# Layout of a streamed weight tensor in HBM: each transfer's 128 rows side by side, in place of one long run for each partition

**Trace summary.** How to read it: one execution, slowest core, us unless ns; L and a number is a source line. 1 busy time by engine, 2 the same in 40 slices (tenths; PEclk the granted TensorE clock), 3 DMA queues, 4 the chain that set the end, 5 groups by cost and what they waited for, 6 DMA issues and landing times.

```text
span 1436.0 us, 9842 instructions; the slowest of 8 cores (1428.6 to 1436.0 us)
## 1 busy us (share of the span) xinstructions
PE 1016.1 (71%) x4600; PEld 367.8 (26%) x4600; DVE 191.1 (13%) x250; ACT 60.5 (4%) x113; POOL 0.5 (0%) x6
## 2 busy tenths in 40 slices
PE   4889999987767776766777776666757754544554
PEld 3445455332222222222222222222214310111111
DVE  6340000621000000001005004022050100000000
ACT  3000000221000000000000000000000000000000
POOL 0000000000000000000000000000000000000000
PEclk9778888799988889889888888987776677766766
DMA  9999999999999999999999999999999999999996
GB/s 297 337 339 343 343 341 344 341 343 339 348 345 343 347 346 348 342 345 344 345 347 346 343 345 345 347 341 344 350 337 340 350 345 342 345 348 346 342 348 229
DMA packets 19376, 488.25 MB, mean 340 GB/s; under 512 B 2436, under 2 KB 2564, under 8 KB 4232
## 3 DMA queue, kind: packets, MB, share of 16 engines
q1 hardware_dynamic: 18432, 486.29, 98.2%
q10 hardware_dynamic: 904, 1.34, 0.3%
HBM read 487.10 MB, written 0.52 MB: 340 GB/s over the span
## 4 chain that ended last, share of the span: by engine, by line
DMA 69%; PE 30%; SPq 1%; ACT 0%; issue 0%; DVE 0%; ACTq 0%
DMA raw<-w_stream 69%; PE ps L345 24%; PE ps L447 2%; PE ps L449 1%; PE ps L450 1%; PE ps L466 1%; SPq L299 0%; SPq L303 0%; PE ps L387 0%; PE ps L400 0%; ACT logits L856 0%; PE ps L413 0%; PE ps L429 0%; ACT L856 0%; PE ps L414 0%
## 5 line engine op out<-in xcount | busy, mean ns | idle before, releaser
L345 PE MATMUL ps<-raw,own 128*64 128x512 f32 (+1 forms) x2304 | 580.5, 744 | 225.7 <-DMA raw<-w_stream 223.3
L345 PEld LDWEIGHTS ps<-raw,own 128*64 128x64 f32 (+1 forms) x2304 | 169.0, 158 | 606.6 <-issue 401.3
L345 PE MATMUL ps<-raw,work 128*64 128x512 f32 x800 | 210.8, 685 | 73.1 <-DMA raw<-w_stream 73.1
L345 PE MATMUL ps<-raw,q 128*32 128x512 f32 x512 | 93.0, 891 | 93.5 <-DMA raw<-w_stream 93.5
L345 PEld LDWEIGHTS ps<-raw,work 128*64 128x64 f32 x800 | 65.6, 156 | 210.1 <-issue 152.2
L345 PEld LDWEIGHTS ps<-raw,q 128*32 128x32 f32 x512 | 20.8, 155 | 164.0 <-DMA raw<-w_stream 97.8
L742 DVE SCALAR_TENSOR_TENSOR work<-ps,root,work 128x512 f32<-128x512 f32 x4 | 3.0, 750 | 284.4 <-ACT work L898 284.4
L753 DVE TENSOR_TENSOR work<-work,cols 128x3968 f32<-128x3968 f32 x8 | 34.3, 4292 | 43.3 <-ACT work L804 43.1
L447 PE MATMUL ps<-work,raw 128*128 128x208 f32 x128 | 34.4, 400 | 4.0 <-DMA raw<-w_stream 4.0
L755 DVE TENSOR_REDUCE work<-work 128x128 f32<-128x3968 f32 x8 | 34.3, 4286 | 0.3
L447 PEld LDWEIGHTS ps<-work,raw 128*128 128x128 f32 x128 | 27.5, 226 | 15.3 <-issue 10.1
(11 more groups left out here) (115 smaller groups left out, 276.8 us busy)
## 6 DMA issues: line engine op xcount, KB each, us to landing
raw<-w_stream SPq DMA_DIRECT2D x114, 4096.0 KB, 27.9
raw<-w_stream SPq DMA_DIRECT2D x4, 1024.0 KB, 27.2
work<-x_t SPq DMA_DIRECT2D x8, 416.0 KB, 11.9
cols<-cols_in ACTq DMA_DIRECT2D x1, 568.0 KB, 19.5
out_t<-bias SPq DMA_DIRECT2D x2, 256.0 KB, 2.2
mats<-mats_in ACTq DMA_DIRECT2D x1, 256.0 KB, 11.9
cols<-cols_in ACTq DMA_DIRECT2D x1, 256.0 KB, 13.1
oh<-one_hot ACTq DMA_DIRECT2D x1, 198.5 KB, 6.2
```

What stands on the lines that cost most here:

```text
L345: mm = nc.tensor.matmul(ps[rows * s:rows * s + rows, bank, :], stationary(kb, s), w, start=kb == 0 and onto is None, stop=kb == k_blocks - 1)
```

**Old kernel.**

- median of 3 runs: 1438.68 us (1437.24 to 1439.08)
- profiled execution, its own time: 1437.78 us
- its span, slowest core (core 7): 1436.0 us
- spans of the 8 cores: 1428.6 to 1436.0 us
- PE busy: 1016.1 us (71%)
- DVE busy, ACT busy: 191.1 us, 60.5 us
- moved by DMA: 488.25 MB, mean 340 GB/s
- mean granted clock, die 0 and die 1: 0.845 and 0.809

**Task.**

```python
# layer 0
z = rms_norm(h) @ w_in_ab                  # 4096 x 8704
q, k, v, gate_a, u_b, gate_b = split(z)
y_a = window_attention(q, k, v, rel_bias, sinks) * silu(gate_a)
y_b = multiscale_pool(u_b, w_pool, pool_scale) * silu(gate_b)
h = h + concat(y_a, y_b) @ w_out_ab        # 4096 x 4096
# layer 1
z = rms_norm(h) @ w_in_c                   # 4096 x 12288
val, glu_gate, gate_c = split(z, 3)
y_c = conformer_conv(val, glu_gate, ...) * silu(gate_c)
h = h + y_c @ w_out_c                      # 4096 x 4096
out = rms_norm(h)[16:]
```

**Patch.** The array that the host lays out is a flat one: for each transfer in turn, the 128 partitions' rows stand one behind the other. A row has 4 chunks (32 KB), or one chunk (8 KB) in the four last transfers. So a large transfer reads one piece of 4 MB from HBM. Before, its 128 rows of 32 KB began 460 x 8 KB = 3.77 MB apart. The number, size and order of the transfers, their place in SBUF, the waits and all the computation are the same.

```diff
@@ SyncE, in build
                 sp.dma_start(raw[:, c % RING:c % RING + n, :].rearrange("p n w -> p (n w)"),
-                             wstream[:, c:c + n, :].rearrange("p n w -> p (n w)")).then_inc(raw_full[c % RING], 16)
+                             wstream[P * CH * c:P * CH * (c + n)].rearrange("(p w) -> p w", p=P)).then_inc(raw_full[c % RING], 16)
@@ on the host, in kernel
-    wstream = np.stack([parts[name][NCH[name] * k + j] for name, k, j in streamed()], 1)
+    blocks = [parts[name][NCH[name] * k + j] for name, k, j in streamed()]
+    wstream = np.concatenate([np.stack(blocks[c:c + n], 1).reshape(-1) for c, n in transfers()])
```

**Outcome.** New time over old: 1.0026, so close to no change.

The changed kernel took 1440.64 us, the median of 20 runs (1437.83 to 1443.8). The kernel before took 1436.92 us, also over 20 runs (1435.06 to 1439.08). The ratio is 1.0026, with a 95% interval of 1.0020 to 1.0033. The kernel became slower by about 3.7 us. The two ranges overlap, so a single run of each could not show it; 20 of each do.

A forecast was written before the change was run, and what follows sets the result against it. The prediction took the weight stream, at 344 to 345 GB/s, to bound the kernel. Its sum was 1438.7 - 0 for the rate, less a microsecond or so for the start, giving 1437 us, range 1412 to 1447 us.

The forecast's parts named there:

- the likeliest case: Whole kernel: no change that can be measured, 1437 us; chance 0.44 for within 0.2%.
- the least likely case: Whole kernel: slower by over 0.2%, chance 0.20.
- The sum: Whole kernel's time: 1438.7 - 0, less a microsecond or so for the start.
- the weight stream bounds the kernel: Weight stream: chain 69% DMA, queue always holding work, 344 to 345 GB/s however busy TensorE is.
- the change touches only addresses: Weight stream's packets: no byte, packet, wait or instruction is removed; only the addresses they read from move.
- one per cent of rate is worth 14 us: Whole weight stream: 486.29 MB at 345 GB/s are 1410 us, so 1% of rate is 14 us.
- The rate argues for a limit that doesn't look at addresses: Weight stream: an even 344 to 346 GB/s points to the DMA engines or their path; then nothing moves.
- the term of 0 for the change of rate: Weight stream: no time gained or lost through rate if the DMA engines or their path are the limit.
- a better served piece of 4 MB may gain 1 to 2%: Weight stream, if shared HBM sets the rate: 4 MB in one piece served better, 1411 to 1425 us.
- the start takes off a microsecond or so: Start of the kernel: a microsecond or so less, subtracted from 1438.7 us.
- The strongest way to the other side: Engines' reads 32 KB apart meet in the same memory parts: rate falls 1% to 342 GB/s, 1453 us.

**Why the prediction was wrong.**

It forecast 1437 us and, as the likeliest case, no change that can be measured (chance 0.44 for within 0.2%, 0.20 for slower). Measured were 1440.64 against 1436.92 us, slower by 0.26% with an interval that begins at 0.20%. The time lies in the range of 1412 to 1447 us, but the rise, which it took for the least likely case, came. The sum started from 1438.68 us, the median of the first three runs of the kernel before; the median of 20 is 1436.92 us. That 1437 us agrees with this second number is luck.

- **That the weight stream bounds the kernel, and that the change touches only addresses: right.** The packets are the same 18432 with the same 486.29 MB, DMA share is 1.00 throughout, and the difference is found in how fast the same packets were served.
- **That one per cent of rate is worth 14 us: right.** The loss is 0.9% of rate for 300 us and 0.5% for 250 us, and the balance of bytes gives 3.2 of the 4.2 us by which the mean span of the profiled execution grew.
- **"The rate argues for a limit that doesn't look at addresses": this step failed, and with it the term of 0 for the change of rate in the sum.** It took the evenness of 344 to 346 GB/s over stages and cores, with DMA share at 1.00, as a sign that the DMA engines or their path are the limit. The changed kernel on one core alone ran at 431 GB/s and took 1149.62 us, where eight cores took 1465.06 us. The limit is shared between cores, and it does look at addresses: with the rows of a transfer side by side the kernel took 1.0026 (1.0020 to 1.0033) of the time before, and 1.0034 (1.0019 to 1.0048) on another chip, with rows 608 KB apart 0.9992 (0.9982 to 1.0002). An even rate shows only that whatever limits is the same everywhere. HBM Reference, section Specifications (TRN2), in the Trainium skill says that two cores share a domain's bandwidth, about 358 GB/s for each, and that a core alone gets about 425 GB/s. The traces agree in kind, with 345 GB/s and 431 GB/s.
- **That a better served piece of 4 MB may gain 1 to 2%: wrong in sign.** No window of the first 600 us became faster. After 600 us the eight cores gained 0.2 to 0.7 GB/s, worth 1 us.
- **That the start takes off a microsecond or so: not borne out.** The first 50 us moved 312.0 GB/s where they had moved 314.9, a loss of 0.4 us.
- **The strongest way to the other side, rows at distances of a power of two: right in direction, not in cause and size.** It gave 1453 us, which lies outside the range that the prediction then stated. With 4 KB of free space behind each row, which makes the distance 36 KB, the kernel was still slower than before, 1.0039 (1.0024 to 1.0053). In DMA: Bandwidth & Descriptors, section Latency and other measured facts, the Trainium skill reports for copies between HBM tensors that padding a very large power-of-two row pitch (4 MiB) by 4 KiB restored the full rate, and advises padding or laying tiles out contiguously. Here the contiguous layout was the slower one against a pitch of 3.77 MB that is no power of two, and the padding didn't help; for this kernel the measurement decides.

**The main cause.** With the rows of each transfer side by side, the memory path that the cores share served the same packets at a lower rate in the first 600 us: 338.8 GB/s against 341.8 from 50 to 350 us and 344.2 against 345.9 from 350 to 600 us, with no loss later. That is 3.2 us. Another 1.4 us lies at the finish: the 16 shares of a transfer land 13.5 us apart at the end of the stream, against 9.5 us before, and the kernel waits for the last. Together they make the 4.6 us by which the last large transfer landed later (1413.1 and 1417.7 us, mean of the cores of one execution each; the mean span rose by 4.2 us).

That the layout is the cause is shown. With the rows 608 KB apart the time was that of before (0.9992), and with the pieces in reverse order the slow part stayed at the start (334.0 GB/s from 50 to 350 us, 342.5 at the end), so it isn't a region of the memory.

Why the loss is an early one is shown in part. The 16 DMA engines of a core begin in step, within 3 us of each other, and drift apart. With the layout unchanged but the engines started some 12 us out of step, the window from 50 to 350 us ran at 339.1 GB/s where the same kernel without the stagger had 333.1 on that chip. So the way in which the engines begin does set the early rate. This run carries two cautions: its extra loads delayed the first weight transfer by 23 us, so that the total did not improve (1465.32 and 1465.06 us), and the old layout, which has a shallower early dip of its own, was never staggered. That the close rows lose by the engines' common step, and not beside it, fits the runs but is not shown. The run with 4 KB of free space behind each row doesn't fit it well: against rows 608 KB apart on the same chip it lost 0.6 GB/s in that window, and 1.3 in the next.

**What stays open.** How the memory makes this layout cost more was not seen; no record shows its banks or channels. Two properties changed together: the rows of one transfer came to lie close together, and a partition's next row no longer begins where its last one ended. The layout with rows 608 KB apart is like the old one in both, and the padded and the reversed one are like the new one in both, so the runs don't say which of them counts. Nor do the runs tell whether it is the 16 engines of one core that disturb each other, or two neighbouring cores, which sweep their own copies at the same pace. One core alone began with its engines 2.2 us apart and had 430 GB/s from 50 to 350 us and 431 later, so without the other cores there is next to no dip. Where between 36 KB and 608 KB the loss ends was not tried, and the kernel before with one core alone neither. Why the engines drift further apart in the close layout is not explained.

**What to carry to other kernels.**

A busy share of 1.00 and an even rate don't say which part of the path is the limit; a run on one core alone shows whether it is something that the cores share. Here the rows of a transfer were already 32 KB long, and putting them side by side gained nothing and lost a quarter of a per cent. Where several layouts will do, time them with all cores at work. To find so small a loss, average the rate over all cores in windows, and ask whether it follows the address or the time; reversing the order of the data answers that.

**What the runs showed of the hardware.**

- One core alone drew 431 GB/s from HBM, with eight at work each drew 340 to 346 GB/s late in the stream, by chip.
- The same kernel before took 1436.92, 1450.57 and 1460.11 us on three chips, a range of 1.6%, six times the effect studied. Only ratios on the same chip can be compared.
- Neighbouring cores (0 and 1, 2 and 3, and so on) tend to end together: 1463.1 and 1463.3 us, 1457.6 and 1457.5 us in one execution. Over the seven runs of the changed kernel on that chip the two cores of a pair ended 1.0 us apart on average, cores of different pairs 2.9 us.
- The stream is slower in its first 350 us in the old layout too (341.8 against 345.8 GB/s later), while the engines' shares land 3 to 5 us apart. Starting them out of step lifted that part in the new layout (333.1 to 339.1 GB/s); in the old one it wasn't tried.
- DMA share was 1.00 at 431 GB/s on one core alone and at 333 GB/s with eight at work, so it doesn't tell how fast the data come.
